# Two more Strassen blocks in the last FFN, and twelve gate sums moved into the forgetting attention

**Profiler page.** How to read it: one execution, slowest core, us unless ns; L and a number is a source line. 1 busy time by engine, 2 the same in 40 slices (tenths; PEclk the granted TensorE clock), 3 DMA queues, 4 the chain that set the end, 5 groups by cost and what they waited for, 6 DMA issues and landing times.

```text
span 2179.3 us, 25068 instructions
## 1 busy us (share of the span) xinstructions
PE 2125.2 (98%) x9497; PEld 1733.9 (80%) x9497; DVE 1718.3 (79%) x1907; ACT 1041.6 (48%) x1357; POOL 105.1 (5%) x208
## 2 busy tenths in 40 slices
PE   5799999999999999999999999999999999999999
PEld 2378877888888888888788888878888888888887
DVE  6789989887777877778887666879788777788786
ACT  1077635444443344443544455555445555465553
POOL 2101100000000000000000000000000000000000
PEclk9999999999999999999999999999999999999999
DMA  9999997789998898899679778857985765576672
GB/s 387 418 359 366 357 389 274 274 304 320 346 346 324 319 339 327 317 333 372 218 259 340 260 272 289 325 193 266 342 295 209 280 239 176 163 255 228 227 266 97
DMA packets 177066, 635.91 MB, mean 292 GB/s; under 512 B 20385, under 2 KB 51377, under 8 KB 150705
## 3 DMA queue, kind: packets, MB, share of 16 engines
q1 hardware_dynamic: 147298, 427.93, 54.4%
q0 software_dynamic: 27792, 201.34, 24.8%
q10 hardware_dynamic: 1856, 5.04, 0.6%
HBM read 616.37 MB, written 17.86 MB: 291 GB/s over the span
## 4 chain that ended last, share of the span: by engine, by line
PE 86%; DMA 6%; DVE 6%; ACT 2%; issue 1%; POOL 0%; ACTq 0%; SPq 0%; DVEq 0%; POOLq 0%
PE ps L2264 39%; PE ps L2270 19%; PE ps L2567 7%; PE ps L2609 5%; PE ps L2573 3%; PE ps L2549 3%; PE ps L2281 3%; DMA gate<-in_ada_w 3%; PE ps L2615 2%; PE ps L2554 1%; DVE wlo L1447 1%; DMA ada_head<-in_ada_w 1%; DVE ada_w L1484 1%; DMA raw<-in_mla_w_o 1%; DVE gate L1484 1%
## 5 line engine op out<-in xcount | busy, mean ns | idle before, releaser
L909 ACT ACTIVATE whi<-raw 128x1024 fp32r<-128x1024 f32 (+1 forms) x651 | 685.7, 1056 | 867.3 <-PE ps L2270 644.4
L1447 DVE TENSOR_TENSOR wlo<-raw,whi 128x1024 fp32r<-128x1024 f32 (+1 forms) x651 | 784.9, 1215 | 337.5 <-ACT whi L909 335.0
L2264 PE MATMUL ps<-whi,hT_hi 128*128 128x512 f32 x1432 | 448.2, 394 | 2.4 <-DVE hT_lo L1875 2.4
L2264 PE MATMUL ps<-whi,hT_lo 128*128 128x512 f32 x1432 | 442.2, 390 | 0.0
L2270 PE MATMUL ps<-wlo,hT_hi 128*128 128x512 f32 x1432 | 383.7, 390 | 0.0
L1484 DVE CUSTOM_DVE_ANT_0 ada_w<-ada_w,c_bc,cols 128x2048 f32<-128x2048 f32 x145 | 339.9, 2346 | 15.1 <-ACT c_bc L1314 8.3
L2270 PEld LDWEIGHTS ps<-wlo,hT_hi 128*128 128x128 f32 x1432 | 269.4, 188 | 56.5
L2264 PEld LDWEIGHTS ps<-whi,hT_lo 128*128 128x128 f32 x1432 | 269.1, 188 | 56.6
L2264 PEld LDWEIGHTS ps<-whi,hT_hi 128*128 128x128 f32 x1432 | 266.4, 188 | 56.3 <-DVE hT_lo L1875 3.0
L1447 DVE TENSOR_TENSOR wlo<-raw_more,whi 128x1024 fp32r<-128x1024 f32 x96 | 116.9, 1221 | 45.8 <-ACT whi L909 44.1
L909 ACT ACTIVATE whi<-raw_more 128x1024 fp32r<-128x1024 f32 x96 | 101.6, 1059 | 95.4 <-PE ps L2615 39.4
(11 more groups left out here) (373 smaller groups left out, 2465.0 us busy)
## 6 DMA issues: line engine op xcount, KB each, us to landing
raw<-in_ffn_w SPq DMA_DIRECT2D x443, 512.0 KB, 5.7
ada_w<-in_ada_w POOLq DMA_DIRECT2D x145, 1024.0 KB, 7.9
raw<-in_fox_w_in SPq DMA_DIRECT2D x96, 512.0 KB, 5.2
raw_more<-in_ffn_w SPq DMA_DIRECT2D x85, 512.0 KB, 5.4
ada_head<-in_ada_w POOLq DMA_DIRECT2D x16, 1024.0 KB, 20.2
raw<-in_mla_w_o SPq DMA_DIRECT2D x32, 512.0 KB, 8.6
raw<-in_fox_w_o SPq DMA_DIRECT2D x32, 512.0 KB, 5.6
gate<-in_ada_w POOLq DMA_DIRECT2D x12, 1024.0 KB, 9.8
```

Of the source, the lines that this page charges most:

```text
L909: nc.scalar.activation(split_hi(pl.unit)[:, 0:n], raw_of(pl.unit)[:, 0:n], ACT.Copy).then_inc(hi_ready, 1)
L1447: nc.vector.tensor_tensor(split_lo(pl.unit)[:, 0:n], raw_of(pl.unit)[:, 0:n], split_hi(pl.unit)[:, 0:n].bitcast(F32), ALU.subtract).then_i ...
L2264: nc.tensor.matmul(ps[:, 2 * pair + t, 0:width], a[:, t * P:(t + 1) * P], w_hi, start=(first and c == 0 and a is hi), stop=False)
```

**Old kernel.**

| what | value |
|---|---|
| time, median of 3 runs | 2181.02 us (2180.96 to 2181.26) |
| the profiled execution | 2181.03 us, of which the span from first to last instruction is 2179.3 us |
| PE, DVE, ACT busy | 98%, 79%, 48% of the span |
| mean granted PE clock | 0.998 |
| DMA | 635.91 MB, mean 292 GB/s |
| FoX's attention | about 1149 to 1409 us of the span |
| last FFN, first six blocks' matrices | about 1452 to 1730 us |

**Reference program.**

```python
c_act = jax.nn.silu(c)
for i in range(DEPTH):
    mod = c_act @ ada_w[i] + ada_b[i]
    sh_a, sc_a, g_a, sh_f, sc_f, g_f = [m[:, None, :] for m in jnp.split(mod, 6, axis=-1)]
    h = x * (1.0 + sc_a) + sh_a
    y = ...   # MLA for i = 0, FoX for i = 1
    x = _layer_norm(DEEPNORM_ALPHA * x + (1.0 + g_a) * y, ln1_g[i], ln1_b[i])
    h = x * (1.0 + sc_f) + sh_f
    y = (jax.nn.silu(h @ w1[i]) * (h @ w3[i])) @ w2[i]
    x = _layer_norm(DEEPNORM_ALPHA * x + (1.0 + g_f) * y, ln2_g[i], ln2_b[i])
```

**Modification.**

`FAST_FROM` goes from 4 to 2: blocks 2 and 3 of the last FFN become Strassen blocks, nine instead of seven, and the mixing of the activations moves from block 3 into block 1. All sums must then be done by the middle of block 1. `one_ada` holds in all steps 0 to 15, and FoX's sums are no longer stopped at `SH_F`, so twelve sums of the last gate are made in FoX and four are left for blocks 0 and 1. The second place of `ada` in a step stands behind the mask, as before. The rest of the diff drops limits and words an assertion.

```diff
-FAST_FROM = 4
+FAST_FROM = 2
...
 def one_ada(i):
 
-    return i % 4 == 2 and i < H
+    return i < H
...
-                    if layer == 0 or pl.ada < ada_end(1, SH_F):
+                    if layer == 0 or pl.ada < len(ADA_ORDER):
                         ada()
                     gap(gaps[0])
...
-                    if layer == 0 and i < TICKS - 1 and i not in (0, 2, 4) or layer == 1 and one_ada(i) and pl.ada < ada_end(1, SH_F):
+                    if layer == 0 and i < TICKS - 1 and i not in (0, 2, 4) or layer == 1 and one_ada(i) and pl.ada < len(ADA_ORDER):
                         ada()
...
-                assert pl.ada == len(ADA_ORDER)
+                assert pl.ada == len(ADA_ORDER), pl.ada
...
-                if k % 4 == 3 and pl.ada < ada_end(1, SH_F):
+                if k % 4 == 3 and pl.ada < len(ADA_ORDER):
                     ada()
```

**Predicted.** PE, busy 98% of the span, was taken to bound the kernel. 2181.03 - 2.74 for the two blocks + 5.4 for FoX's stall = 2183.7 us, range 2178.0 to 2190.0.

**Outcome.** Change in run time: +0.19%.

The changed kernel takes **2184.88 us** (median of 20 runs, 2181.95 to 2189.12) against 2181.14 of the kernel before (median of 20 runs, 2178.92 to 2183.35): a ratio of 1.0019, with a 95% interval of 1.0012 to 1.0025. That is 3.7 us longer, where the prediction had 2.7 over the kernel before; it lies in the stated range, 1.2 above the forecast of 2183.7, and under the 0.2% that the prediction called too little to tell from no change, though the interval leaves out 1. In the profiled execution the span is 2183.8 us, 4.5 more than before.

A forecast was written before the change was run, and what follows sets the result against it.

The forecast's parts named there:

- The two blocks: Last FFN: two plain blocks turned Strassen take 2.74 us off PE's stream, with the added work hidden.
- The moved mixing: FFN block 1: one-time mixing of the inputs, moved from block 3, costs between 0 and 1.35 us, taken as 0.
- The long steps at 0: FoX steps 0 to 11, about 18 us long: added sums cost 0, or at worst a later split.
- DVE's own time absorbed: FoX steps 12 to 15: DVE needs 7.76 us against PE's 7.35, losing 1.6 over four; PE would not see it.
- The chain of five loads: FoX, step 12 to step 18's sum: five loads through one buffer make PE 5L - 29.6 late, 5.4 us.
- L: Landing time of a 1 MB sum load in FoX's short steps, the unknown, taken as 7.0 us.
- Those waits are parts of the same lateness, not more of it: FoX before step 18's sum: PE's waits for mask and reciprocal behind held sums add nothing to the final lateness.
- The clock: In rival B: PE's waits may also lower its granted clock to 0.50, one such stretch costing 1.7 us.
- rival B: FoX's short steps: loads take as long as in the FFN, 8.4 us; PE 12.4 late, 2190.7 us; chance 0.17.
- Where the waits stand: FoX steps 13 to 18: DVE waits for landings, 1.5 to 3 us each; PE idle in steps 15 to 18.
- The estimate of 4.4 us for a landing: Skill page's price for a 1 MB load in FoX: 2.0 us plus bytes over 436 GB/s; no stall, 2178.3.
- rival A: FoX's short steps: loads keep up, landing at or under 5.9 us; PE waits for nothing, 2178.3 us; chance 0.25.

The follow-up runs named there:

- the last run: Changed kernel with a tenth Strassen block, a third buffer in steps 12 to 15 and third sums in steps 1, 3, 5 and 7: 2178.76 us.
- the best run: Changed kernel with a tenth Strassen block, third sums in eight long steps and one sum in each short step: 2177.87 us.

**Why the prediction was right, and where it was short.**

**The two blocks: right.** 2.74 forecast, 2.6 in the trace; the run with the sums elsewhere came to 2178.47 where the blocks alone were to give 2178.3.

**The moved mixing: right at 0.** ACT idles 1.66 us before the first of the extra weights (timeline of ACT in the changed kernel), where it had idled 3.55; the 1.66 is the rhythm of its neighbours:

```profile
1552.93 1.06 ACT L909 ACTIVATE whi<-raw_more 128x1024 fp32r<-128x1024 f32 x1 [1.66 <-DMA raw_more<-in_ffn_w]
1555.64 1.06 ACT L909 ACTIVATE whi<-raw_more 128x1024 fp32r<-128x1024 f32 x1 [1.66 <-PE ps L2270]
```

**The long steps at 0: right**, with PE busy 174.00 of 174.00. The loads there slowed, which the prediction had not written: their median went from 5.1 us to 6.5, the longest from 7.6 to 10.5.

**DVE's own time absorbed: right**, by the run without the four loads. The 0.8 us that is left there follows a load of step 18, not the sums' work.

**The chain of five loads: DVE held by landings was right, the size short.** The term was 5L - 29.6 with L = 7.0. The chain as it ran gives (1411.45 - 1360.39)/5 - 2.65 = 7.56 for the landing and the small gaps behind it, so 5 x 7.56 - 29.6 = 8.2 us late, and FoX lost 8.3. By the medians' 6.5, L would be 7.2. The mean was well guessed, but not its spread: 5 to 6 where another load of 1 MB is beside it for under half of the way, 6 to 9 where for over half, and 11 beside the gate's load as well, a load of 1 MB that the prediction's traffic per step left out. That the chain's length gives the loss to 0.1 us is in part luck. The formula counts one buffer's loads, while 4.8 of DVE's 8.6 us of waits were for the other buffer's, and in the run with the sums alone the chain's last sum waited for nothing at the same loss. What the experiments show is the two buffers: without the four loads, or with a third buffer, the short steps take 47.6 and 47.5 us.

**"Those waits are parts of the same lateness, not more of it": it held here, but not as a rule.** In the changed kernel PE had waited 5.5 us and lost 1.6 to the clock on the way, and came to the last low half 0.1 us after it was done. Both accounts reach the same place, so these runs don't say which of the two set the end, and the number held. The run with two doubled steps parts them: its last sums waited for no load, PE waited for nothing after the scores of step 15, and the short steps were 2.6 us longer than before. Lateness on the way costs PE its share even where it is made up at the end.

**The clock: left out of the forecast, and nothing on top of it here.** It stood in rival B only, for long waits. The changed kernel, well inside the range, shows it with 1.6 us, about the 1.7 that rival B had for one such stretch. But without it PE would have waited for the last low half until about the same time, so it doesn't explain why the loss exceeds the forecast; the landings do.

**Where the waits stand: nearly right.** DVE waited in steps 13 to 18 by 1.0 to 3.1 us, three of the five times by 1.5 or more; PE waited from step 14 on, a step earlier than written, and for the last low half not at all.

**The estimate of 4.4 us for a landing was too short here.** By the Trainium skill's page "DMA: Bandwidth & Descriptors" (anatomy of a DMA, the gpsimd path) it would have given rival A and 2178.3. The nearly lone loads took 5.0 to 5.2 in the run without the four, and the overlapping ones of the changed kernel 6.2 to 11.4; the measurement decides.

**What to carry to other kernels.**

Before moving work that needs a transfer, write down the chains through its buffers: with two buffers every load waits for the sum before the last, so n pieces of work cost about n/2 x (work + issue + landing), and that must fit the stage, not the engine's busy share. Of the twelve new second sums nine stand in steps of 18 us, where PE lost nothing; the other three, beside the one that step 14 had, cost 6 to 8 us in steps of 7. Move those to the longer steps, or give the short ones a third buffer. And compare the lateness at every point of the way with the slack of the engine that sets the end: an engine that is always busy doesn't win back what it has waited, and behind a wait its clock may fall. It fell here behind waits of 1.9 and 2.6 us (the second in the run with the sums alone, 0.50 from 1394 to 1397), and not behind one of 2.0 in the last run.

**What the runs showed of the hardware.**

In the same steps of the same kernel the landing of a 1 MB load ranged from 4.9 to 11.4 us, according to what else was in flight: 5.0 to 5.2 with weight loads of 0.5 MB alone (in the run without the four loads), 4.9 to 6.3 with another 1 MB load beside it for under half of the way, 6.2 to 9.4 with one for over half, and 11.4 with the gate's load, issued by ACT, beside it for most of the way and other sums' loads too. With three buffers the median was 7.1, against 6.2 for the changed kernel's loads in the same stretch, and nobody waited before step 18: a longer landing with an earlier issue beat a shorter one with a late issue. In the best run the DMA engines stood at a share of 1.00 and 364 GB/s for 174 us without one wait of PE, more than the 341 GB/s at 0.94 that the prediction used as the FFN's crowded point.
